# Two SBUF tiles instead of four PSUM banks as accumulators of a gathered weighted sum

## The chip, the cores and the metric

The kernel runs on one core of one Trainium2 chip. The metric is the device time in microseconds (us) of one execution. Five engines work side by side on a core and meet through semaphores: TensorE (PE in the profile), VectorE (DVE), ScalarE (ACT), GpSimd (POOL) and the sync engine (SP), which here only issues DMAs. Matrix products land in PSUM, which has 8 banks of 2 KB in each of the 128 partitions; the other data of the engines lies in SBUF.

## The reference, cut to what matters

The model has two layers over 512 latent and 256 context tokens of width 1024. Each layer mixes tokens (attention beside a recurrence) and then every token goes through a mixture of many small experts (PEER). It is this second part that the change touches. For each block of 128 tokens:

```python
q = (hb @ wq).reshape(n, PEER_HEADS, 2, PEER_HALF)
s = einsum('thpk,hpnk->thpn', q, keys)             # 8 heads, 2 sides, 128 keys
s1, i1 = top_k(s[:, :, 0], 16); s2, i2 = top_k(s[:, :, 1], 16)
...                                                # top 16 of the 256 sums of pairs
eidx = take_along_axis(cidx, pos, axis=-1)         # 8 x 16 = 128 experts for a token
gw = softmax(sc)
a = einsum('thkd,td->thk', u_tab[eidx], hb)        # a gathered row of 1024 against the token
w = gelu(a) * gw
out = einsum('thk,thkd->td', w, v_tab[eidx])       # weighted sum of 128 gathered rows
```

So each token needs 128 rows of the table `u` and 128 rows of the table `v`, each row 1024 numbers of 4 bytes, picked by its own routing. Layer 0 does this for 768 tokens, layer 1 for 512.

## The kernel before, in words

Everything is in float32. The gather is `stage_peer_gather`, run once in each layer, over token tiles of 128 tokens, one token on each partition: 6 tiles in layer 0 and 4 in layer 1. A tile has 128 slots (8 heads by 16 experts). One indirect DMA for a slot brings, for each of the 128 tokens, its own row of the table: 128 rows of 4 KB, 512 KB in all, into one place of a ring of 16 (`rows`, the name `ring` in the code). GpSimd issues these DMAs (L1393). It reads the expert numbers from the SBUF tile `expert` and builds the transfer from them.

The work goes in turns of 128 slots. A *u turn* of a tile takes 128 dot products: VectorE multiplies a gathered tile of rows with the tokens, which TensorE had turned into PSUM, and sums along the row (L1589). A *v turn* takes the weighted sum: VectorE multiplies the gathered rows with a weight for each token and adds that to an accumulator (L1595), or, for the first two slots, which start the accumulators, only multiplies (L1593). There are two accumulators, for even and for odd slots, `acc(0)` and `acc(1)`, so that a step never reads what the step just before it is writing. The order of the turns is u0, u1, v0, u2, v1, ... and at the end v of the last but one tile and v of the last tile. It is the same in both engines' programs, since both are written out from the list `turns`.

While VectorE is in the u turn of tile t it also does the routing of tile t+1: after every fourth slot one of 32 steps of `route` (maxima, indices, a 2048 wide comparison of candidates, softmax). The last tile's u turn has no routing, and v turns have none. Below, the u turns with routing are called *routed*; the last u turn of a layer and the two v turns after it are *unrouted*.

The order around the change is set by semaphores. GpSimd waits until the slot of the ring is free (`consumed`), VectorE until the rows have landed (`fetched`) and until its own step before the last is complete. After a v turn ScalarE copies the first accumulator to `y_tok` (L1440), VectorE adds the second (L1558), TensorE turns the sum into PSUM banks where the accumulators were (L1414), and VectorE adds it to the residual stream (L1567). For the last two v turns of a layer this chain stands between the turns; for the others it is done in the middle of the next u turn.

Two other places of the kernel are spoken of below, since they show how VectorE and GpSimd get on: the norm (`stage_norm`, L391 and L399), and the recurrence of layer 1 (`stage_s5_scan`), where GpSimd multiplies tiles in SBUF (L2110) while VectorE works (L2047).

Of the kernel before, what the change touches and what calls it, by code (L numbers as in the profile page):

```python
# [20 lines left out]
P = 128  # L21
D = 1024
# [1301 lines left out]
def stage_peer_gather(nc, g, layer, hi, lo, scores_d, n, spans):  # L1324
# [9 lines left out]
    with ExitStack() as stack:  # L1334
        a = Arena(nc, stack)
# [20 lines left out]
        ring = a.sb("rows", [P, RING, D])  # L1356
        junk = a.sb("junk", [P, 2, D])
        y_tok = a.sb("y_tok", [P, D])
        (loaded, ident_ready, score_loaded, score_used, routed, soft_in, soft_out, turned, dotted, gelued, weighed,
         mixed, half_kept, summed, y_turned, added, own_v) = a.sem(  # L1360
            "loaded", "ident_ready", "score_loaded", "score_used", "routed", "soft_in", "soft_out", "turned",
# [5 lines left out]
        ps = g.ps  # L1367
        H, ACC = 0, 4 * BANK
# [2 lines left out]
            return ps[:, H + (t % 2) * D:H + (t % 2 + 1) * D]  # L1371

        def acc(half):
            return ps[:, ACC + half * D:ACC + (half + 1) * D]

        @block.sync
        def _(sp):
# [48 lines left out]
        @block.scalar  # L1426
        def _(act):
            def soft(t):
                act.wait_ge(soft_in, t + 1)
                nc.scalar.activation(gate[:, t], gate[:, t], ACT.Exp).then_inc(soft_out, 1)  # L1430

            def gelu(t):
                act.wait_ge(dotted, t + 1)
                nc.scalar.activation(weight[:, t], dots[:, t], ACT.Gelu).then_inc(gelued, 1)

            def keep_half(t):
                act.wait_ge(mixed, t + 1)
                if t:
                    act.wait_ge(y_turned, t)
                nc.scalar.copy(y_tok[:], acc(0)).then_inc(half_kept, 1)  # L1440

            nc.scalar.copy(ident_r[:], g.ident[:]).then_inc(ident_ready, 1)
            soft(0)
            for kind, t in turns:
                if kind == "u":
                    if t + 1 < NT:
                        soft(t + 1)
                    gelu(t)
                else:
                    keep_half(t)  # L1450

        @block.vector
        def _(dve):
# [102 lines left out]
            def sum_halves(t):  # L1556
                dve.wait_ge(half_kept, t + 1)
                nc.vector.tensor_tensor(y_tok[:], y_tok[:], acc(1), ALU.add).then_inc(summed, 1)  # L1558
# [16 lines left out]
            for i, (kind, t) in enumerate(turns):  # L1575
# [6 lines left out]
                for s in range(SLOTS):  # L1582
                    at = i * SLOTS + s
                    row = ring[:, at % RING, :]
                    dve.wait_ge(fetched[at % RING], 16 * (rounds + at // RING + 1))
                    if at >= 2:
                        dve.wait_ge(consumed, at - 1)
                    if kind == "u":
                        last = nc.vector.tensor_tensor_reduce(  # L1589
                            out=junk[:, s % 2], in0=row, in1=tile_h(t), scale=1.0, scalar=0.0, op0=ALU.mult,  # L1590
                            op1=ALU.add, accum_out=dots[:, t, s:s + 1])
                    elif s < 2:
                        last = nc.vector.tensor_scalar(acc(s % 2), row, weight[:, t, s:s + 1], None, ALU.mult)  # L1593
                    else:
                        last = nc.vector.scalar_tensor_tensor(  # L1595
                            out=acc(s % 2), in0=row, scalar=weight[:, t, s:s + 1], in1=acc(s % 2),
                            op0=ALU.mult, op1=ALU.add)
                    last.then_inc(consumed, 1)
                    if kind == "u":
                        if t + 1 < NT and s % STRIDE == STRIDE - 1:  # L1600
                            route(t + 1, s // STRIDE)
                        if t >= 1 and s == 6:
                            weigh(t - 1)
                        if t >= 2 and s == 10:
                            sum_halves(t - 2)
                        if t >= 2 and s == 14:
                            add_y(t - 2)
                    elif t == NT - 2 and s == 6:
                        weigh(NT - 1)
# [579 lines left out]
def peer(nc, g, layer, t0, until=99):  # L2189

    n = T - t0
    spans = [(0, LAT, CTX, 0)] + ([(LAT, T, 0, 1)] if t0 == 0 else [])
    with ExitStack() as stack:
        a = Arena(nc, stack)
        scores_d = nc.dram_tensor(f"scores{layer}", (n // P, P, 2 * PEER_H, KEYS), F32).ap()
        with ExitStack() as inner:
            b = Arena(nc, inner)
            hi = b.sb("h_hi", [P, DK, n], F32R)
            lo = b.sb("h_lo", [P, DK, n], F32R)
            with ExitStack() as scope:  # L2200
                c = Arena(nc, scope)
                q_t = c.sb("peer_q", [P, 2 * PEER_H, n])
                wq = g.d["peer_wq"][layer].rearrange("(k p) n -> p k n", p=P)
                blocks = column_blocks(0, channel_units(q_t, 2 * PEER_H))
                with ExitStack() as early:
                    room = Arena(nc, early).sb("peer_wq_in", [P, W_RING * DK * W_COLS])
                    ring = [q_t[:].rearrange("p k t -> p (k t)")[:, r * DK * BANK:(r + 1) * DK * BANK]
                            .rearrange("p (k c) -> p k c", k=DK) for r in range(2)]
                    stage_norm(nc, g, layer, 1, t0, hi, lo, room, wq, blocks, latents_first=True,
                               later=None if layer else ([(1, 2), (1, 3)], ring))  # L2210
                    stage_project_split(nc, g, "peer_wq", hi, lo, wq, blocks, room)
                stage_scores(nc, g, layer, q_t, scores_d, n)
            if until >= 7:
                stage_peer_gather(nc, g, layer, hi, lo, scores_d, n, spans)
# [190 lines left out]
```

## Time and profile before

| | us |
|---|---|
| median of 3 runs | 5947.49 (5940.05 to 5950.68) |
| the profiled execution | 5947.1 |
| its span | 5945.2 |
| VectorE busy | 4635.3 (78%) |
| GpSimd busy | 2712.2 (46%) |
| VectorE, dot products L1589, 1280 of them | 1495.9 |
| VectorE, weighted sums L1595, 1260 of them | 1534.7 |
| GpSimd, gathers L1393, 2560 of them | 1224.2 + 1208.4 |

The times of the table come from one profiled execution, except for the first line. The span runs from the first to the last instruction of the program; the 1.9 us around it are in the execution's own time. Two things have to be kept in mind. Instructions on VectorE overlap at their ends, so that the duration that the profile gives for one is longer than the distance from its start to the start of the next. And a GpSimd gather in the profile is the building of the transfer; the transfer itself goes on afterwards and is told by its landing.

### The profile page before, as it was taken

To read this page: it belongs to the slowest core of one execution; us is meant where nothing else is said; L and a number is where in the kernel's file an instruction comes from. 1 tells how busy PE (TensorE), PEld (TensorE's weight loads), DVE (VectorE), ACT (ScalarE), POOL (GpSimd) and SP (SyncE) were. 2 spreads that over 40 slices of the span, in tenths; PEclk is the share of its full clock that TensorE was granted. 3 is DMA by queue.
4 is the path that set the end of the run, shared out by engine and by line. 5 is a ranking of instruction groups with operands and counts; after the bars stand their busy time and mean duration, and the time that the engine had idled before them with its cause. 6 is when DMAs were issued, how large, how long until landed. Compare 5 with 4: busy or idle time off the path is not lost. (4 is left out here: it accounts for less than half of the span.)

```text
span 5945.2 us, 34963 instructions
## 1 busy us (share of the span) xinstructions
PE 1851.9 (31%) x9653; PEld 1332.5 (22%) x9653; DVE 4635.3 (78%) x7521; ACT 686.9 (12%) x973; POOL 2712.2 (46%) x2768
## 2 busy tenths in 40 slices
PE   6987888900000000000000089677670000000001
PEld 5854875800000000000000054433360000000001
DVE  3145753189999999999999813699329999999998
ACT  2124221100000000000000113444110000000000
POOL 0000320045676676767777400154005567677774
PEclk8978988955555555555555589888885555555555
DMA  4111011168999999999999610111127899999997
GB/s 150 50 58 61 5 29 64 64 241 318 379 389 402 350 409 343 410 374 372 410 409 409 268 39 1 31 46 46 66 73 310 318 358 409 376 370 409 409 409 281
DMA packets 477615, 1473.71 MB, mean 248 GB/s; under 512 B 55510, under 2 KB 124876, under 8 KB 474860
## 3 DMA queue, kind: packets, MB, share of 16 engines
q0 software_dynamic: 368640, 1342.34, 58.0%
q1 hardware_dynamic: 104336, 120.65, 6.2%
q10 hardware_dynamic: 4444, 8.48, 0.4%
q8 instruction: 77, 1.26, 0.1%
q14 instruction: 118, 0.97, 0.0%
HBM read 1458.72 MB, written 12.58 MB: 247 GB/s over the span
## 5 line engine op out<-in xcount | busy, mean ns | idle before, releaser
L1393 POOL DMA_INDIRECT rows<-peer_u,expert x1280 | 1224.2, 956 | 1282.9 <-DVE expert L1540 729.7
L1595 DVE SCALAR_TENSOR_TENSOR banks<-rows,weight,banks 128x1024 f32<-128x1024 f32 x1260 | 1534.7, 1284 | 5.8 <-DMA rows<-peer_v,expert 5.7
L1589 DVE CUSTOM_DVE_ANT_0 junk<-rows,banks 128x1024 f32<-128x1024 f32 x1280 | 1495.9, 1213 | 31.0 <-DMA rows<-peer_u,expert 19.0
L1393 POOL DMA_INDIRECT rows<-peer_v,expert x1280 | 1208.4, 944 | 461.6 <-issue 230.1
L1414 PE MATMUL banks<-ident,y_tok 128*128 128x128 f32 x80 | 19.7, 427 | 3088.0 <-DVE y_tok L1558 3088.0
L1414 PEld LDWEIGHTS banks<-ident,y_tok 128*128 128x128 f32 x80 | 15.7, 224 | 3090.7 <-DVE y_tok L1558 3090.7
L2110 POOL TENSOR_TENSOR prods<-s,cos 128x512 f32<-128x512 f32 x64 | 81.1, 1267 | 646.0 <-DVEq L2095 646.0
L1004 POOL TENSOR_TENSOR z<-expo,keep_k 128x384 f32<-128x384 f32 x28 | 30.8, 1106 | 644.2 <-ACT expo L980 644.2
L1407 PE MATMUL banks<-ident_r,h_hi 128*128 128x128 f32 x80 | 33.6, 420 | 529.6 <-DVEq L1611 516.1
L1440 ACT COPY y_tok<-banks 128x1024 f32<-128x1024 f32 x10 | 10.1, 1012 | 1575.8 <-DVEq L1611 1575.8
L1970 PE MATMUL banks<-u_t,b_t 128*128 128x512 f32 (+1 forms) x256 | 126.6, 654 | 105.1 <-DVEq L2074 104.1
L1430 ACT ACTIVATE gate<-gate 128x128 f32<-128x128 f32 x10 | 3.1, 310 | 1341.4 <-DVE gate L1518 1341.4
L1407 PEld LDWEIGHTS banks<-ident_r,h_hi 128*128 128x128 f32 x80 | 26.5, 331 | 530.4 <-DVEq L1611 516.5
L741 DVE TENSOR_REDUCE neg_max<-banks 128x1 f32<-128x768 f32 (+1 forms) x80 | 68.1, 851 | 85.5 <-PE banks L700 85.5
L472 PE MATMUL banks<-h_hi,peer_wq_hi 128*128 128x512 f32 (+1 forms) x384 | 119.1, 364 | 26.1 <-DVE peer_wq_lo L501 22.1
L1982 PE MATMUL banks<-prods,c_t 128*128 128x512 f32 x256 | 120.8, 615 | 9.2 <-POOL prods L2110 9.2
L501 DVE TENSOR_TENSOR peer_wq_lo<-peer_wq_in,peer_wq_hi 128x2048 fp32r<-128x2048 f32 x16 | 36.5, 2292 | 107.9 <-ACT peer_wq_hi L519 107.9
L1259 DVE SCALAR_TENSOR_TENSOR x_t<-banks,mod,x_t 128x512 f32<-128x512 f32 (+1 forms) x24 | 15.2, 659 | 131.4 <-PE banks L1247 131.4
L472 PE MATMUL banks<-h_hi,peer_wq_lo 128*128 128x512 f32 (+1 forms) x384 | 117.1, 359 | 0.0
L472 PE MATMUL banks<-h_lo,peer_wq_hi 128*128 128x512 f32 (+1 forms) x384 | 117.1, 359 | 0.0
L1465 DVE MAX8 best<-score 128x8 f32<-128x128 f32 x160 | 34.8, 279 | 103.6 <-DMA score<-scores 103.4
L1072 DVE TENSOR_TENSOR pairs<-banks,masks 128x1024 f32<-128x1024 f32 x48 | 58.5, 1218 | 66.2 <-PE banks L1122 66.2
(367 smaller groups left out, 5565.5 us busy)
## 6 DMA issues: line engine op xcount, KB each, us to landing
rows<-peer_u,expert POOLq DMA_INDIRECT x1280, 9.5
rows<-peer_v,expert POOLq DMA_INDIRECT x1280, 10.2
peer_wq_in<-peer_wq SPq DMA_DIRECT2D x16, 1024.0 KB, 5.3
ada_ring<-ada_w SPq DMA_DIRECT2D x32, 512.0 KB, 3.9
y_t<-ev_w_in SPq DMA_DIRECT2D x12, 1024.0 KB, 5.3
ada_ring<-ada_w SPq DMA_DIRECT2D x6, 2048.0 KB, 9.3
scores<-score_out SPq DMA_DIRECT2D x10, 1024.0 KB, 3.9
score<-scores SPq DMA_DIRECT2D x10, 1024.0 KB, 7.8
```

The lines of the kernel that those rows point to most:

```text
L472: last = nc.tensor.matmul(ps[0:m, at + b0:at + b1], w[:, b % RING, k, place:place + m], h[:, k, t0 + b0:t0 + b1], start=start, stop=stop)
L501: nc.vector.tensor_tensor(of_block(w_lo, b), of_block(w_raw, b), of_block(w_hi, b).bitcast(F32), ALU.subtract).then_inc(lo_ready, 1)
L741: nc.vector.tensor_reduce(neg_max[:, u % 2], scores_at(u, 0, n), AX.X, ALU.max, negate=True).then_inc(max_ready, 1)
L1072: nc.vector.tensor_tensor(pairs[:, n % 2], ps[:, GRAM + (n % 2) * 1024:GRAM + (n % 2) * 1024 + 1024], masks[:], ALU.mult).then_inc(pairs_r ...
L1393: pool.indirect_dma_start(out=ring[:, at % RING, :], out_offset=None, in_=tables[kind == "v"], in_offset=bass.IndirectOffsetOnAxis(ap=expe ...
L1407: nc.tensor.matmul(out, hi[:, k, t * P:(t + 1) * P], ident_r[:], start=True, stop=False)
L1414: last = nc.tensor.transpose(ps[:, ACC + k * P:ACC + (k + 1) * P], y_tok[:, k * P:(k + 1) * P], g.ident[:])
L1589: last = nc.vector.tensor_tensor_reduce(out=junk[:, s % 2], in0=row, in1=tile_h(t), scale=1.0, scalar=0.0, op0=ALU.mult, op1=ALU.add, accu ...
L1595: last = nc.vector.scalar_tensor_tensor(out=acc(s % 2), in0=row, scalar=weight[:, t, s:s + 1], in1=acc(s % 2), op0=ALU.mult, op1=ALU.add)
L1970: last = nc.tensor.matmul(ps[:, BU + part * 1024 + lo:BU + part * 1024 + hi], b_t[:, part, unit], u_t[:, j, lo:hi], start=True, stop=True)
L1982: last = nc.tensor.matmul(out, c_t[:, which, unit], prods[:, n % 2, c], start=(i == 0 and d == 0 and c == 0), stop=(i == 3 and d == 1 and ...
L2110: last = nc.gpsimd.tensor_tensor(prods[:, b, c], s[:, b, part, CTX:T], table[:, b, CTX:T], ALU.mult)
```

## The change

The two accumulators become a new SBUF tile of 128 partitions by 2 by 1024 numbers (8 KB in each partition). Every line that names `acc` now reads and writes that tile: L1593 and L1595 on VectorE (the accumulator is both an input and the output of L1595), L1440 on ScalarE and L1558 on VectorE. TensorE's turned sum (L1414) stays in the PSUM banks that the accumulators used. No instruction is added, removed or moved on any engine, and no wait is changed.

```diff
@@ stage_peer_gather
         ring = a.sb("rows", [P, RING, D])
         junk = a.sb("junk", [P, 2, D])
         y_tok = a.sb("y_tok", [P, D])
+        sums = a.sb("row_sums", [P, 2, D])
...
         def acc(half):
-            return ps[:, ACC + half * D:ACC + (half + 1) * D]
+            return sums[:, half]
```

## Rows read from the trace of the kernel before

**Rows 1.** The page: costliest groups, and the DMA queues.
```profile
L1393 POOL DMA_INDIRECT rows<-peer_u,expert x1280 | 1224.2, 956 | 1282.9 <-DVE expert L1540 729.7
L1595 DVE SCALAR_TENSOR_TENSOR banks<-rows,weight,banks 128x1024 f32<-128x1024 f32 x1260 | 1534.7, 1284 | 5.8 <-DMA rows<-peer_v,expert 5.7
L1589 DVE CUSTOM_DVE_ANT_0 junk<-rows,banks 128x1024 f32<-128x1024 f32 x1280 | 1495.9, 1213 | 31.0 <-DMA rows<-peer_u,expert 19.0
L1393 POOL DMA_INDIRECT rows<-peer_v,expert x1280 | 1208.4, 944 | 461.6 <-issue 230.1
...
q0 software_dynamic: 368640, 1342.34, 58.0%
```

**Rows 2.** Stretches: a routed u turn, a v turn, an unrouted v turn.
```profile
core 0: us, PE busy (x) PEld busy (x) DVE busy (x) ACT busy (x) POOL busy (x), PEclk, DMA share, GB/s
...
2521.00:2721.00 200.00, 5.28 (x24) 5.09 (x24) 199.79 (x472) 3.67 (x4) 128.93 (x133) 0.50 0.96 357
2723.00:2875.00 152.00, 0.00 (x0) 0.00 (x0) 152.00 (x128) 0.00 (x0) 114.33 (x123) 0.50 1.02 408
3042.00:3207.00 165.00, 0.00 (x0) 0.00 (x0) 162.99 (x129) 0.16 (x1) 120.23 (x129) 0.50 1.03 410
```

**Rows 3.** Timeline, start of a v turn: start, length, work; merged where alike.
```profile
2722.39 0.29 DVE L1547 TENSOR_TENSOR gate<-gate,gate_sum 128x128 f32<-128x128 f32 x1
...
2722.48 1.01 POOL L1393 DMA_INDIRECT rows<-peer_v,expert  x1 [0.31 <-issue]
2722.68 2.47 DVE L1593 TENSOR_SCALAR banks<-rows,weight 128x1024 f32<-128x1024 f32 x2
...
2725.06 6.05 DVE L1595 SCALAR_TENSOR_TENSOR banks<-rows,weight,banks 128x1024 f32<-128x1024 f32 x5
...
2726.72 0.94 POOL L1393 DMA_INDIRECT rows<-peer_v,expert  x1 [0.31 <-issue]
2727.96 0.94 POOL L1393 DMA_INDIRECT rows<-peer_v,expert  x1 [0.30 <-issue]
```

**Rows 4.** Issue to landing of the gathers from 2723 to 2740 us.
```profile
DMA to landing us min/median/max: 5.7/5.9/6.3
```

**Rows 5.** The same from 2822 to 2875 us, end of that v turn.
```profile
DMA to landing us min/median/max: 9.5/10.3/12.1
```

**Rows 6.** The same from 3043 to 3207 us, an unrouted v turn.
```profile
DMA to landing us min/median/max: 17.5/18.9/19.9
```

**Rows 7.** Timeline, two wide routing steps of u turns.
```profile
1977.77 2.29 DVE L1481 TENSOR_TENSOR cand<-cand,best_key 128x2048 f32<-128x2048 f32 x1
1978.46 2.40 POOL L1393 DMA_INDIRECT rows<-peer_u,expert  x1 [0.30 <-issue]
...
2621.08 2.27 DVE L1504 TENSOR_TENSOR cand<-best 128x2048 f32<-128x2048 f32 x1
2621.35 2.82 POOL L1393 DMA_INDIRECT rows<-peer_u,expert  x1 [0.30 <-issue]
```

**Rows 8.** One line, L1393: duration in ns min/median/max.
```profile
L1393 POOL DMA_INDIRECT rows<-peer_u,expert x1280: 932/937/2822, 1254.1 to 5551.2; - x183
L1393 POOL DMA_INDIRECT rows<-peer_v,expert x1280: 932/937/2452, 1636.0 to 5883.9; - x183
```

**Rows 9.** Timeline of the recurrence of layer 1.
```profile
3827.11 1.26 POOL L2110 TENSOR_TENSOR prods<-s,cos 128x512 f32<-128x512 f32 x1 [472.49 <-DVEq L2095]
3827.12 2.08 DVE L2047 SCALAR_TENSOR_TENSOR phase<-whole,phase 128x768 f32<-128x768 f32 x1
...
3828.34 3.21 POOL L2110 TENSOR_TENSOR prods<-s,sin 128x512 f32<-128x512 f32 x2
```

**Rows 10.** One line each, L2047 and L2110: duration in ns min/median/max.
```profile
L2047 DVE SCALAR_TENSOR_TENSOR phase<-whole,phase x32: 957/2069/2075, 3811.9 to 4154.2; 128x768 f32<-128x768 f32 x32
L2110 POOL TENSOR_TENSOR prods<-s,sin x64: 1262/1278/1997, 3828.3 to 4178.3; 128x512 f32<-128x512 f32 x64
```

**Rows 11.** One line each, L391 and L399, norm: duration min/median/max.
```profile
L391 DVE SCALAR_TENSOR_TENSOR x_n<-x_t,gs,banks x56: 473/743/748, 58.4 to 4296.4; 128x512 f32<-128x512 f32 x32, 128x256 f32<-128x256 f32 x24
L399 DVE SCALAR_TENSOR_TENSOR h_lo<-x_n,mod,h_hi x56: 477/745/751, 60.5 to 4298.0; 128x512 fp32r<-128x512 f32 x32, 128x256 fp32r<-128x256 f32 x24
```

**Rows 12.** One line, L749, attention: duration min/median/max.
```profile
L749 DVE TENSOR_SCALAR probs<-probs,inverse x80: 352/620/621, 372.8 to 3750.9; 128x768 f32<-128x768 f32 x64, 128x256 f32<-128x256 f32 x16
```

**Rows 13.** Timeline within an unrouted v turn.
```profile
3050.64 0.93 POOL L1393 DMA_INDIRECT rows<-peer_v,expert  x1 [0.30 <-issue]
3050.68 0.28 DVE L1553 TENSOR_TENSOR weight<-weight,gate 128x128 f32<-128x128 f32 x1
```

**Rows 14.** Timeline from an unrouted v turn to the last one.
```profile
5737.93 1.01 ACT L1440 COPY y_tok<-banks 128x1024 f32<-128x1024 f32 x1 [165.53 <-DVEq L1611]
...
5744.51 2.47 DVE L1593 TENSOR_SCALAR banks<-rows,weight 128x1024 f32<-128x1024 f32 x2
```

## The prediction

> **What bounds the kernel now.** I read the page first, for who is busy in the gather. VectorE's dot products and weighted sums, 1495.9 and 1534.7 us, are the largest groups and have hardly any idle time ahead of them, 31.0 and 5.8 us; GpSimd issues 2560 gathers in 2433 us of busy time, and the DMA queue of the gathers moves 1342 MB [rows 1]. That looks like a kernel bound by VectorE, but the page averages over stages, so I asked for stretches. In a routed u turn and in the v turn after it VectorE is busy all the time (199.79 of 200 and 152.00 of 152 us). But in the v turn the DMA queues are at 408 GB/s, and in an unrouted v turn, where they are at 410 GB/s, the same 128 steps take some 165 us instead of 152 [rows 2]. 410 GB/s is a ceiling: 512 KB by it is 1.28 us for a slot, and 165 / 128 = 1.29 us is what the turn shows. So three rates stand close together, and their order matters:
> - VectorE: five merged steps take 6.05 us and one lasts 1.284, so starts are (6.05 - 1.28) / 4 = 1.19 us apart [rows 1, 3];
> - GpSimd: a gather starts every 2727.96 - 2726.72 = 1.24 us when it is free to, 0.94 of work and 0.30 of issue [rows 3];
> - the transfers: 1.29 us.
> A v turn after a routed u turn runs at VectorE's 1.19 only because it begins with a full ring. In the routed turn a slot takes 201 / 128 = 1.57 us, landing takes 5.9 us, so 4 of 16 slots are in flight and 12 are ready [rows 2, 4]. That is 16 x 1.19 - 5.9 = 13.2 us in hand. In the turn GpSimd falls behind by 128 x 0.05 = 6.4 us and the landing grows from 5.9 to 12.1, by 6.2 us [rows 4, 5]: 0.6 us is left at its end. The reserve is just used up. In the unrouted turns there is none, with 18.9 us from issue to landing [rows 6].
>
> **Part 1: the duration of a step on VectorE.** Before, L1595 has one input and the output in PSUM; now all are in SBUF. The nearest pair in the trace are two instructions of the same kind with a scalar from SBUF, 512 numbers: L391 takes its second input from PSUM, 743 ns, and L399 takes all from SBUF, 745 ns [rows 11]. I take nothing for 1280 steps; the bounds are 0.1 us either way, what an odd copy could cost or save. The Trainium skill (VectorE: DVE Perf Modes, the errata section) gives a fixed 58 cycles from SBUF and 120 from PSUM, by which a step would be shorter by 62 cycles, 65 ns; the pair just named does not show it. Even a shorter step has little to win: the 0.6 us in hand at the end of each of the 6 v turns that follow a routed u turn, 4 us in all, since in the others the transfers set the pace already. The first two steps of a v turn (L1593, 20 in all, one input) may go at two numbers a cycle: 768 numbers take 620 ns in L749 against 957 in a step with two inputs [rows 10, 12], so 1.28 may become some 0.75. That is 20 x 0.5 = 10 us at most, on an engine that waits for rows later in the same turn: nothing.
>
> **Part 2: the read port.** This is the part that decides. VectorE's step now has two tensor inputs in SBUF, the rows and the accumulator. I looked for such instructions beside gathers. Two wide routing steps are of that kind, and the gather that meets them takes 2.40 and 2.82 us instead of 0.937: in both it ends 0.80 to 0.82 us after VectorE's instruction (1977.77 + 2.29 = 1980.06 against 1980.86, and 2623.35 against 2624.17) [rows 7]. The longest gathers of the whole trace are these, 2822 ns in u turns, and 2452 where the gather was for a v turn but issued in a routed u turn [rows 8]. The small L1547 shows the same to scale: 1.01 us, ending 0.81 after it [rows 3]. So a gather needs something from SBUF about 0.12 us after its start, waits for the end of VectorE's instruction, and then has 0.81 us to go. That something can only be the expert numbers. In L1595 of before none of the gathers in v turns is held: the accumulator came from PSUM. The instruction kind of the change is seen to do it in the recurrence: L2047 takes 2.08 us instead of 0.957 while GpSimd's multiply holds, and then GpSimd's next one takes 1.997 instead of 1.262 [rows 9, 10]. Both sides wait for whoever came first. The Trainium skill (SBUF — State Buffer, Who interferes with whom) says that a VectorE instruction with two SBUF inputs contends with a GpSimd instruction that reads SBUF; these rows agree.
>
> Now the price. In a v turn VectorE's steps follow at 1.19 us with at most 1.19 - 1.05 = 0.14 us between one reading and the next (1.05 is 1024 numbers at (2270 - 957) / (2048 - 768) = 1.03 ns each [rows 7, 10]). A gather's read that was let through at the end of one step wants the port again 1.24 us later, 0.05 us after the end of the next. It may slip through the gap once or twice, each time 0.05 later, and then it hits the following step and waits for its end. If it never slips through, there is a row for every second step, 2.38 us; if always, 1.24, and the transfers' 1.29 is the pace.
> - As long as rows are ready, VectorE goes on at 1.19 and GpSimd delivers, at worst, every 2.38. With 16 in the ring and 5.9 us to landing, n = 16 + (1.19 n - 5.9) / 2.38 gives n = 27 steps in 32 us.
> - Then VectorE waits for rows, and its gaps grow. The pace S lies between 1.29 and 2.38. For a read that comes at any point of S, the port is taken with a chance of 1.19 / S and then for half of 1.19 on average: S = 1.24 + 1.19 x 0.595 / S, so S = 1.66. I take that; it lies nearer to the lower end, as a waiting VectorE leaves the port free.
> - Six v turns after routed u turns (v0 to v3, v0 and v1): 32 + 101 x 1.66 = 200 us against 152.5, +47 each, +285.
> - The last v turn of each layer starts after the chain of copy, add and turning, 5744.51 - 5737.93 = 6.6 us, in which the ring fills [rows 14]: 27 steps at 1.29 and 101 at 1.66 are 203 us against 159 (165 less about 6 landed in that pause), +44, twice, +88.
> - The v turns after an unrouted u turn have no ready rows. VectorE starts a step as each lands, 1.29 apart, and a read due 1.24 after the last comes just ahead of the end of a step and passes there. That can stay as it is (0) or fall into the pace of 1.66 (+47). Half of it, twice: +48.
> - The chain itself (copy and add from SBUF) I take at nothing, by the 2 ns of rows 11.
> The sum is +421 us. From the profiled execution's 5947.1, which is the median to within 0.4 us, that is 6368; I say 6370. With S = 1.29 everywhere after the reserve, it is 32 + 101 x 1.29 = 162, +10 six times: 6007. With 2.38 it is +120 six times, 35 + 240 - 159 = +116 twice and 128 x 2.38 - 165 = +140 twice: 7180.
>
> **The rivals.**
> *The two engines fall into step, 5985 us.* If GpSimd's read, with the handing over of the port, keeps VectorE's next step back by 0.05 us or more, then VectorE's own pace becomes 1.24, and the read always arrives in time. Each of the six v turns takes 128 x 1.24 = 159 us, +6.5, in all +39, and the unrouted ones stay with the transfers. For it: both sides queue fairly [rows 9]. Against it: L1553, a small instruction with two SBUF inputs that started 0.04 us after a gather, shows its usual 0.28 us, so the read held it by little [rows 13]. The point from which it decides is 1.24 - 1.19 = 0.05 us of delay.
> *The steps do not hold GpSimd, and the time is not slower, 5943 us.* The rows would then be of wide routing steps only, and a step shorter by the 65 ns above would win the 4 us in hand. It decides if a gather is never lengthened beside L1595. Against it stand rows 7 to 10. The Trainium skill speaks for it in the same section: it infers that two-input instructions leave descriptor generation alone, since they take only the read side of the pair; rows 7 disagree.
> *VectorE never lets go, some 7200 us.* If the port stays taken from one step to the next, gathers move only when VectorE is out of rows, in bunches, or every second step at best: the upper end above. For it: lengths of 1.28 at distances of 1.19 overlap by 0.09. Against it: that overlap need not be in the reading.
>
> **How the numbers follow.** The forecast has 0.52, the engines in step 0.28, not held 0.12, never lets go 0.08. Within 0.2% (12 us), which a measurement of this kernel cannot tell from no change, falls most of the third, 0.10, and 0.02 goes to faster; slower has 0.88. The forecast's own range is 6250 to 6600. The whole range reaches down to the engines in step, 5965, and up to 6600; it leaves out the rest.
>
> **What would show it.** In the new profile: L1595's duration stays near 1.28 (part 1). The gathers of v turns have a mean well above 0.94, near 1.3 to 1.7, with most of the excess in ends 0.81 us after a step of VectorE; those of u turns stay at 0.956. VectorE's idle time ahead of L1595 grows from 5.8 to about 400 us and is ended by landings; the time from issue to landing in v turns falls to 4 to 6 us, and the GB/s there falls from 408 to some 320. In step, instead: gathers barely longer, VectorE's steps 1.24 apart, no idle time. I am wrong if gathers in v turns stay at 0.944, or if VectorE's steps themselves get longer by more than 0.05 us.

## The result, and the profile after

Before 5943.47 us (median of 10 runs), after 5962.41 us (10 runs, 5957.43 to 5967.73): a ratio of 1.0031, 95% interval 1.0021 to 1.0041. The change costs 18.9 us, 0.31%, and the interval leaves out 1. The forecast of 6370 us was far off, and the time lies 2.6 us below the lower end of the whole range, 5965; what happened is the rival in which the two engines fall into step. The profiled execution of after has a span of 5959.0 us and took 5960.9 us.

The costliest groups of the page, in the columns of [rows 1]. All lines stand one lower than before.

```profile
L1394 POOL DMA_INDIRECT rows<-peer_u,expert x1280 | 1228.1, 959 | 1296.0 <-DVE expert L1541 728.4
L1596 DVE SCALAR_TENSOR_TENSOR row_sums<-rows,weight,row_sums 128x1024 f32<-128x1024 f32 x1260 | 1574.1, 1309 | 6.2 <-DMA rows<-peer_v,expert 5.9
L1590 DVE CUSTOM_DVE_ANT_0 junk<-rows,banks 128x1024 f32<-128x1024 f32 x1280 | 1490.2, 1213 | 25.8 <-DMA rows<-peer_u,expert 17.4
L1394 POOL DMA_INDIRECT rows<-peer_v,expert x1280 | 1232.2, 963 | 441.1 <-issue 367.9
```

The forecast's two marks are missing. The gathers of the v turns have a mean of 0.963 us, not 1.3 to 1.7 (0.944 before), and VectorE waits 6.2 us ahead of its weighted steps, not 400. The group that grew most is the weighted step itself, 1574.1 us of 1260 against 1534.7. The gathers of v turns grew by 23.8 us, more than half of it in the two v turns right behind an unrouted u turn: there 109 and 106 of the 128 gathers last longer than 0.96 us, most of them because they come just ahead of a step's end and wait some 0.04 us for it. Those turns are not longer by it.

Stretches of after: a v turn, the unrouted u turn behind it, the unrouted v turn behind that.

```profile
core 0: us, PE busy (x) PEld busy (x) DVE busy (x) ACT busy (x) POOL busy (x), PEclk, DMA share, GB/s
2731.00:2889.00 158.00, 0.00 (x0) 0.00 (x0) 157.93 (x129) 0.31 (x1) 119.00 (x127) 0.50 1.03 409
2889.00:3049.00 160.00, 1.97 (x8) 1.57 (x8) 154.78 (x265) 1.04 (x1) 120.88 (x129) 0.50 1.03 409
3049.00:3215.00 166.00, 0.00 (x0) 0.00 (x0) 162.78 (x131) 0.31 (x1) 127.00 (x129) 0.50 1.03 409
```

Against [rows 2]: the v turn fills 158 us instead of 152, with VectorE busy throughout and the transfers at 409 GB/s, 408 before; the unrouted v turn is as it was. The u turn between them is shorter than before. Turn by turn, from VectorE's first start to its last end:

| turns | before, us | after, us | difference |
|---|---|---|---|
| six v turns after a routed u turn | 152.6 | 157.6 | +5.0 each, +30.0 |
| unrouted u turn, layer 0 | 166.2 | 159.9 | -6.3 |
| unrouted u turn, layer 1 | 166.3 | 160.8 | -5.5 |
| the other twelve | 158.9 to 200.9 | each within 0.4 | +0.2 in all |

The first three rows make +18.2 us, the medians' difference to within 0.7. (The two profiled spans differ by 13.8: in that of after the first turn began 6.6 us earlier, in stages that the change doesn't touch, and the stretch between the layers took 2.2 us more.)

Why a v turn takes 157.6 is seen in the timeline of after: start, length, engine and line, merged where instructions follow without idle time.

```profile
2738.75 12.51 DVE L1596 SCALAR_TENSOR_TENSOR row_sums<-rows,weight,row_sums 128x1024 f32<-128x1024 f32 x10
2740.05 0.94 POOL L1394 DMA_INDIRECT rows<-peer_v,expert  x1 [0.31 <-issue]
2741.30 0.94 POOL L1394 DMA_INDIRECT rows<-peer_v,expert  x1 [0.30 <-issue]
...
2746.27 0.94 POOL L1394 DMA_INDIRECT rows<-peer_v,expert  x1 [0.30 <-issue]
2747.51 0.94 POOL L1394 DMA_INDIRECT rows<-peer_v,expert  x1 [0.30 <-issue]
```

VectorE's ten steps start (12.51 - 1.32) / 9 = 1.243 us apart. The gathers start (2747.51 - 2740.05) / 6 = 1.243 apart, and the first of them stands 2740.05 - (2738.75 + 1.243) = 0.06 us behind the start of a step. The whole turn looks so: by the single records of the trace, 117 or 118 of its 127 distances between steps are 1.235 to 1.247 us, 1.242 in the mean, and 110 to 114 of some 118 gathers stand 0.058 to 0.066 us behind a step's start, whereas in before they drifted past the steps by 0.05 a step. VectorE's pace has become GpSimd's. Five steps of a turn are 1.196 apart, two behind the short ones below and three behind the late gather below, until a gather has drifted to that place again; with the two short steps that gives +5.0 and not 6.5, 128 steps at 0.05.

Once in a v turn a gather comes late, when GpSimd had to wait for a free slot of the ring:

```profile
2795.86 8.61 DVE L1596 SCALAR_TENSOR_TENSOR row_sums<-rows,weight,row_sums 128x1024 f32<-128x1024 f32 x7
...
2797.17 0.94 POOL L1394 DMA_INDIRECT rows<-peer_v,expert  x1 [0.30 <-issue]
2798.84 1.59 POOL L1394 DMA_INDIRECT rows<-peer_v,expert  x1 [0.73 <-DVE row_sums L1596]
2800.74 0.94 POOL L1394 DMA_INDIRECT rows<-peer_v,expert  x1 [0.30 <-issue]
```

It starts 2798.84 - 2798.35 = 0.49 us into a step, takes 1.59 us and ends at 2800.43, 0.80 us after the end of that step (2798.35 + 1.28 = 2799.63), just like the held gathers of [rows 7]. Three gathers later the 0.06 us are back. So a gather that comes in the middle of a step is held, as forecast; in these turns that happens about once in 128.

One line each of after: duration in ns as min/median/max, first and last start.

```profile
L1596 DVE SCALAR_TENSOR_TENSOR row_sums<-rows,weight,row_sums x1260: 1271/1318/1335, 1653.7 to 5916.4; 128x1024 f32<-128x1024 f32 x180
L1594 DVE TENSOR_SCALAR row_sums<-rows,weight x20: 745/752/754, 1652.4 to 5759.3; 128x1024 f32<-128x1024 f32 x20
```

A step that a gather keeps back lasts 1.318 us; the same step with no gather beside it lasts 1.279 (run e3 below, 1.284 in before). The first two of a turn last 0.752, which was estimated at 0.75.

What is given back: since VectorE is slower, more rows are ready when a v turn ends. The times from issue to landing from 2836 us to the end of that turn:

```profile
DMA to landing us min/median/max: 8.3/9.1/10.1
```

In [rows 5] they had grown to 12.1 us. The last rows of the six turns now land 5.0 to 6.7 us before VectorE uses them, and did so by 0.1 to 0.9 before. After the last such turn of a layer comes the unrouted u turn, bound by transfers, and it uses them up: -6.3 and -5.5 us.

### The profile page after: what moved, and what is told of

It is laid out like the page before. It is cut to its first block and busy times, and to the rows that moved or that the text cites. A ratio compares the mean times of both kernels' runs of the same rounds, so it can differ in the third digit from the quotient of the medians.

```text
span 5959.0 us, 34963 instructions
## 1 busy us (share of the span) xinstructions
PE 1847.7 (31%) x9653; PEld 1329.1 (22%) x9653; DVE 4657.9 (78%) x7521; ACT 687.4 (12%) x973; POOL 2739.9 (46%) x2768
## 5 line engine op out<-in xcount | busy, mean ns | idle before, releaser
L1394 POOL DMA_INDIRECT rows<-peer_u,expert x1280 | 1228.1, 959 | 1296.0 <-DVE expert L1541 728.4
L1596 DVE SCALAR_TENSOR_TENSOR row_sums<-rows,weight,row_sums 128x1024 f32<-128x1024 f32 x1260 | 1574.1, 1309 | 6.2 <-DMA rows<-peer_v,expert 5.9
L1394 POOL DMA_INDIRECT rows<-peer_v,expert x1280 | 1232.2, 963 | 441.1 <-issue 367.9
```

The source lines that it names most:

```text
L1394: pool.indirect_dma_start(out=ring[:, at % RING, :], out_offset=None, in_=tables[kind == "v"], in_offset=bass.IndirectOffsetOnAxis(ap=expe ...
L1596: last = nc.vector.scalar_tensor_tensor(out=acc(s % 2), in0=row, scalar=weight[:, t, s:s + 1], in1=acc(s % 2), op0=ALU.mult, op1=ALU.add)
```

## Experiments

Times are device microseconds, the run before beside them from the same chip. Where no interval is given it is one profiled run of the kernel; the before of 5943.19 is a median of nine runs, the others are single runs. The ten runs of before span 12 us, so a difference of a few microseconds between single runs says nothing, and the turns in the traces are what is compared. The diffs show the lines that matter, with ... where lines are left out. L1596 and L1394 stand some lines lower where lines were added.

### Which operand does it: output or second input

One kernel has only the output in SBUF, the other only the second input (`acc_p` is the old PSUM region).

```diff
 e1_out_sbuf (the first two slots go to PSUM too, and the slots are not summed up)
-    out=acc(s % 2), in0=row, scalar=weight[:, t, s:s + 1], in1=acc(s % 2),
+    out=acc(s % 2), in0=row, scalar=weight[:, t, s:s + 1], in1=acc_p(s % 2),
...
 e2_in_sbuf (L1440 and L1558 read acc_p as well; not summed up either)
+    out=acc_p(s % 2), in0=row, scalar=weight[:, t, s:s + 1], in1=acc(s % 2),
...
```

> Only the output of a weighted-sum step lies in SBUF; its second input stays in PSUM, where the first two slots put their products (so the slots are not summed up). Theory 1, GpSimd's read of the expert numbers keeps the step back through the port of the second SBUF input: with one SBUF tensor input there is nothing to keep back, steps start 1.19 us apart, a v turn after a routed u turn lasts 152.6 us, GpSimd's gathers drift against the steps, time as before, 5943 to 5950. Theory 2, SBUF accumulators make a step 0.05 us longer by themselves, by the write: 1.24 apart, 157.6 us, 5962.

> The mirror of it: the second input of a weighted-sum step lies in SBUF, its output in PSUM (the slots are not summed up). Theory 1: two SBUF tensor inputs, so the step is kept back: 1.24 us apart with a GpSimd gather starting at a fixed 0.06 us after each step's start, v turn 157.6 us, time as with the change, 5960 to 5965. Theory 2 by the write: 1.19 us, 152.6 us, 5943 to 5950; theory 2 by the read cannot be told from theory 1 here.

Measured: 5943.43 us for the output alone (before 5937.72), 5964.73 for the input alone (before 5937.72). The timeline of the first, in the middle of a v turn:

```profile
2039.30 13.19 DVE L1599 SCALAR_TENSOR_TENSOR row_sums<-rows,weight,banks 128x1024 f32<-128x1024 f32 x11
2039.55 0.93 POOL L1397 DMA_INDIRECT rows<-peer_v,expert  x1 [0.30 <-DVE row_sums L1599]
...
2048.24 0.94 POOL L1397 DMA_INDIRECT rows<-peer_v,expert  x1 [0.30 <-issue]
```

(13.19 - 1.28) / 10 = 1.19 us a step, gathers drifting (0.25 us behind a step at 2039.55, 0.61 at 2048.24), turn 152.6 us: as before the change, though this single run is 5.7 us slower. And the second:

```profile
2039.46 11.29 DVE L1599 SCALAR_TENSOR_TENSOR banks<-rows,weight,row_sums 128x1024 f32<-128x1024 f32 x9
2039.52 0.94 POOL L1397 DMA_INDIRECT rows<-peer_v,expert  x1 [0.31 <-issue]
...
2048.24 0.94 POOL L1397 DMA_INDIRECT rows<-peer_v,expert  x1 [0.30 <-issue]
```

(11.29 - 1.33) / 8 = 1.245 us, the gather 0.06 us behind a step, turn 157.9 us. The second SBUF input does all of it; where the result is written leaves the turn as it was.

### Is a step slower by itself, or by the gathers

SP brings the rows of the v turns with plain transfers, so that GpSimd has nothing to do there; the control has the accumulator in PSUM.

```diff
 e3_sp_sbuf (accumulator in SBUF), e4_sp_psum (in PSUM)
+    sp.wait_ge(consumed, at - RING + 1)
+    sp.dma_start(ring[:, at % RING, :], g.d["peer_v"][layer, s * P:(s + 1) * P, :])\
+        .then_inc(landed_v[at % RING], 16)
...
```

> Accumulators in SBUF, but the transfers of the v turns are plain DMAs of 128 neighbouring rows issued by SP (not the routed rows), so GpSimd reads nothing in v turns but for the first 16 slots of the next u turn. Theory 1: steps start 1.19 us apart as long as rows are ready, with no 1.24 anywhere but in the last 16 steps of a turn. Theory 2 (slower by itself): 1.24 us in the whole turn. The time is not compared with before, since the transfers are others, but with the next kernel: theory 1 gives the same within 2 us, theory 2 some 5 us for each of 6 turns, +30.

> The same plain transfers by SP with the accumulators in PSUM, the control of the one before (not the routed rows). Both theories: steps 1.19 us apart while rows are ready.

Measured: 5976.71 and 5969.13 us. With no gathers beside them the steps with two SBUF inputs are 1.196 us apart all through the turn (152.1 us), and never 1.24, while the transfers go on at 398 GB/s: the slowing is the doing of GpSimd's gathers, not of the rows as they land. The duration of the steps of e3:

```profile
L1615 DVE SCALAR_TENSOR_TENSOR row_sums<-rows,weight,row_sums x1260: 1273/1279/1286, 1656.0 to 5932.0; 128x1024 f32<-128x1024 f32 x180
```

The two totals were expected within 2 us of each other and are 7.6 apart, but they don't compare the accumulators: the control's v turns are longer, 160.4 to 162.5 us, as VectorE waits 7 to 9 us for SP's transfers at their end, where GpSimd already issues the next turn's gathers. In e3 the first of them is held, as follows.

One thing nobody had expected. Each such v turn of e3 still meets one gather, the first of the next u turn:

```profile
2141.36 25.19 DVE L1615 SCALAR_TENSOR_TENSOR row_sums<-rows,weight,row_sums 128x1024 f32<-128x1024 f32 x21
...
2149.39 17.98 POOL L1409 DMA_INDIRECT rows<-peer_u,expert  x1 [162.08 <-DVE row_sums L1615]
```

It takes 17.98 us, past 15 steps, and ends 0.8 us after the last step of the turn. It is so in all six turns (17.97 to 17.98), and the u turn behind waits about 6 us for rows. In e4 the same gather takes 0.94 us. So back to back steps with two SBUF inputs can keep a waiting gather for long.

### A faster step: a constant in place of the weight

```diff
 e5_imm_sbuf (accumulator in SBUF), e6_imm_psum (in PSUM)
-    out=acc(s % 2), in0=row, scalar=weight[:, t, s:s + 1], in1=acc(s % 2),
+    out=acc(s % 2), in0=row, scalar=0.0078125, in1=acc(s % 2),
```

> Accumulators in SBUF, and the weight of a step is a constant in the instruction instead of a number in SBUF (so the sum is not the weighted one), which should bring the steps to 1.14 us apart, as the dot products are. Theory 1 (in step): GpSimd's next read is now due 1.24 - 1.14 = 0.10 us after the step's boundary instead of 0.05. If what a read keeps VectorE back (0.05 to 0.08 us by the phase in the changed kernel) is less than that, the two fall out of step: gathers wait for whole steps, rows come at 1.6 to 2.4 us, v turns of 190 to 270 us, and the kernel gets far slower, 6300 to 6900. Theory 2 (a step is 0.05 us longer by itself): 1.19 us apart, v turn 152.6 us, 5945. If the hold can stretch to 0.10: 1.24 apart and 5962.

> The constant weight with the accumulators in PSUM, control of the one before. Steps 1.14 us apart; GpSimd is not held; the reserve of ready rows runs out before the end of a v turn, so it is no shorter than some 152 us, and the time stays at 5940 to 5947 by both theories.

Measured: 6110.19 and 5938.38 us (before 5943.19). The timeline of e5, the same stretch:

```profile
2038.92 18.24 DVE L1596 SCALAR_TENSOR_TENSOR row_sums<-rows,row_sums 128x1024 f32<-128x1024 f32 x16
2038.97 1.97 POOL L1394 DMA_INDIRECT rows<-peer_v,expert  x1 [0.30 <-issue]
2041.24 1.96 POOL L1394 DMA_INDIRECT rows<-peer_v,expert  x1 [0.30 <-issue]
2043.51 1.97 POOL L1394 DMA_INDIRECT rows<-peer_v,expert  x1 [0.30 <-issue]
```

Steps (18.24 - 1.22) / 15 = 1.135 us apart, gathers 1.97 us long and 2.27 apart: two steps for each. This is the forecast's picture, out of step, one row for every second step while the ring lasts; then VectorE waits and the gathers mix short and long. The v turns take 168 to 180 us, except those with no rows in hand, which stay at 165.4. The expectation (6300 to 6900, v turns of 190 and more) was too high; one line of e5 tells why:

```profile
L1394 POOL DMA_INDIRECT rows<-peer_v,expert x1280: 932/976/2452, 1631.1 to 6059.2; - x183
```

The median gather lasts 0.976 us, though the held ones last 1.97. Once VectorE waits for rows, most gathers come just ahead of a step's end, wait some hundredths of a microsecond, and the median distance between steps is the transfers' 1.28. The control shows none of it: its faster step wins nothing, since the transfers bound the turn (151.9 to 152.5 us).

### Does the pace follow GpSimd's

Half rows (256 KB a slot) take the transfers out of the way; each row is read twice over.

```diff
 e7_half_sbuf (accumulator in SBUF), e8_half_psum (in PSUM)
...
-    out=ring[:, at % RING, :], out_offset=None, in_=tables[kind == "v"],
+    out=ring[:, at % RING, 0:D // 2], out_offset=None, in_=tables[kind == "v"],
-    row = ring[:, at % RING, :]
+    row = ring[:, at % RING, 0:D // 2].unsqueeze(1).to_broadcast([P, 2, D // 2])
...
```

> Accumulators in SBUF, and each gather brings half a row (256 KB for a slot instead of 512), which VectorE reads twice, so its steps keep their 1024 numbers (not the routed rows). The transfers now take 0.64 us for a slot and bound nothing; GpSimd's 1.24 and VectorE's pace do. Theory 1 and the theory that the reserve and the unrouted turns swallowed part of the loss: against the next kernel the 6 v turns after routed u turns lose 5.0 us each as before, 30 us, and the rest about nothing, since GpSimd's 1.24 is the pace of the unrouted turns in both: the following unrouted u turn gives back up to 6 us in each layer. If the step costs 0.05 us everywhere: 10 v turns by 6.4, 64 us.

> The half rows with the accumulators in PSUM, control of the one before. Unrouted turns at GpSimd's pace: 128 x 1.24 = 159 us instead of 165; routed pairs at VectorE's 354 us; about 5943 - 2 x 2 x 6 = 5920.

Measured in six and four runs: 5926.0 us, ratio to before 0.9971 (0.9958 to 0.9983), and 5886.93, ratio 0.9907 (0.989 to 0.9923). The control was expected at 5920 and came out 33 us below: only its v turns right behind an unrouted u turn go at GpSimd's pace (159.7 and 160.1 us), while its unrouted u turns and last v turns begin with rows in hand and take 152.3 to 153.2. The SBUF kernel is 39.1 us behind its control, and its timeline tells why it is more than the 30 expected:

```profile
2039.19 10.08 DVE L1599 SCALAR_TENSOR_TENSOR row_sums<-rows,weight,row_sums 128x1024 f32<-128x1024 f32 x8
2039.27 0.95 POOL L1397 DMA_INDIRECT rows<-peer_v,expert  x1 [0.30 <-DVE row_sums L1599]
...
2045.52 0.95 POOL L1397 DMA_INDIRECT rows<-peer_v,expert  x1 [0.30 <-DVE row_sums L1599]
```

Here a gather starts every (2045.52 - 2039.27) / 5 = 1.250 us, and VectorE's steps are (10.08 - 1.32) / 7 = 1.251 apart. VectorE took on GpSimd's new period to 1 ns. The six v turns take 158.6 us against 152.6 (+36), the last one of layer 1 5.8 us more, of layer 0 5.3; the unrouted u turns give back 2.7 and 2.9, the v turns behind them 0.2 and 0.7: +41 in all.

### Where does the step break: GpSimd slower, VectorE faster

First a small clear on GpSimd after each gather of a v turn, meant to slow its pace past what VectorE would follow.

```diff
 e9_slow_sbuf, e10_slow_psum (control)
...
+    nc.gpsimd.memset(pad[:, 0:4], 0.0).then_inc(padded, 1)
```

> As with the change (accumulators in SBUF), and GpSimd clears 4 columns of a spare tile after each gather of a v turn, so its own period grows from 1.24 to some 1.35 to 1.40 us. Theory 1 (in step by a narrow window): the next read is now due 0.15 to 0.20 us after a step's boundary, past the 0.06 at which it sat in the changed kernel; it is held to the end of the step, rows come every second step (2.39 us) while rows are ready, v turns go to 170 to 200 us, time 6080 to 6200. If VectorE could be kept back by any amount: steps at GpSimd's new period of 1.35 to 1.40 us, v turn 173 to 179 us, and no gather longer than 1.1 us.

> The same slower GpSimd with the accumulators in PSUM, control of the one before. Nothing holds a gather; the supply is 1.35 to 1.40 us for a slot, so the reserve of 13 us is gone after 60 to 80 steps: v turns of 155 to 165 us after routed u turns, 173 to 179 in the unrouted ones, 5980 to 6040.

Measured: 5961.72 and 5944.81 us (before 5939.15). The edit missed its aim of 1.35 us and more, and both times fell short of what was expected: the clear of 4 columns takes 0.12 us and lies in the 0.30 us between two gathers, of which 0.19 are left; the period is 1.249 us, and VectorE follows it, with the gather 0.07 us behind its start.

Then VectorE's side, with a narrower step.

```diff
 e11_w1008 (0:1008), e12_w984 (0:984); the columns left out are not summed up
-    out=acc(s % 2), in0=row, scalar=weight[:, t, s:s + 1], in1=acc(s % 2),
+    out=acc(s % 2)[:, 0:984], in0=row[:, 0:984], scalar=weight[:, t, s:s + 1], in1=acc(s % 2)[:, 0:984],
```

> As with the change, but a weighted-sum step covers 1008 of the 1024 columns (the last 16 are not summed up), so its own distance is 1.18 us instead of 1.196. To be in step VectorE has to be kept back by 0.063 instead of 0.047 us, with the gather starting 0.08 instead of 0.064 us after the step. Theory 1: still in step at 1.24, v turns 157.6 us, time 5958 to 5964, although each step has less to do. Theory 2 (0.05 us longer by itself): 1.226, v turns 155.6 us.

> The same with 984 columns (40 are not summed up): own distance 1.154 us, so 0.089 us to be kept back and a gather starting 0.105 us after the step. The constant-weight steps showed gathers missed from 0.05 us on, and their reading starts some 0.05 us earlier, since they fetch no weight: the window of a step with a weight should end at 0.09 to 0.10. Theory 1: out of step, gathers of 1.96 us at every second step at first, v turns of 165 to 180 us, time 6050 to 6150: a step with 2% less to do makes the kernel 2% slower. Theory 2: 1.20 us apart, v turn 153 us, 5945.

Measured: 5961.82 and 6094.73 us (before 5939.15). At 1008 columns the engines are in step: 1.24 us apart, gathers 0.08 us behind a start, v turns 157.3 to 157.6 us, although the step by itself takes 1.18 (those that no gather keeps back are 1.178 to 1.181 us apart, and 1.153 to 1.155 at 984 columns). At 984 they are not:

```profile
2039.47 17.50 DVE L1596 SCALAR_TENSOR_TENSOR row_sums<-rows,weight,row_sums 128x984 f32<-128x984 f32 x15
2039.57 1.94 POOL L1394 DMA_INDIRECT rows<-peer_v,expert  x1 [0.30 <-DVE row_sums L1596]
2041.81 0.94 POOL L1394 DMA_INDIRECT rows<-peer_v,expert  x1 [0.30 <-issue]
2043.06 1.93 POOL L1394 DMA_INDIRECT rows<-peer_v,expert  x1 [0.30 <-DVE row_sums L1596]
```

A gather 0.10 us behind a step's start is held to its end and takes 1.94 us, the next passes, and so on: two rows in 2043.06 - 2039.57 = 3.49 us, for three steps. The v turns after routed ones take 164 to 180 us. Sixteen columns less leave the time as it is, forty less make it 133 us longer: less work on VectorE, a slower kernel.

Then the clear large enough to count.

```diff
 e13_slower_sbuf, e14_slower_psum (control)
+    pad = a.sb("pad", [P, 160])
...
+    nc.gpsimd.memset(pad[:], 0.0).then_inc(padded, 1)
```

> The first try to slow GpSimd changed its period by 6 ns only, since a clear of 4 columns hid in the 0.30 us between gathers. Now it clears 160 columns after each gather of a v turn, for a period of about 1.35 to 1.45 us; accumulators in SBUF. Theory 1 (in step by a narrow window): the read is due 0.15 to 0.25 us after a boundary and is held to the step's end; gathers of 1.8 us at every second step while rows are ready, v turns of 175 to 200 us, time 6080 to 6200. If VectorE could be kept back by any amount: steps at GpSimd's new period, no gather above 1.1 us, v turns of 173 to 185 us.

> The same slower GpSimd with the accumulators in PSUM, control: no gather is held, steps 1.19 us apart until the ready rows are gone, then GpSimd's period; v turns of 157 to 170 us after routed u turns, 173 to 185 in the unrouted ones, 5990 to 6060.

Measured: 6384.38 us against 5999.30 (before 5940.97). GpSimd's period is 1.354 us in the control, whose v turns after routed ones take 159.0 to 159.4 us and those right behind an unrouted u turn 166.4 and 166.9, where 173 to 185 was expected. With the accumulator in SBUF:

```profile
2061.16 18.02 DVE L1601 SCALAR_TENSOR_TENSOR row_sums<-rows,weight,row_sums 128x1024 f32<-128x1024 f32 x15
...
2063.66 1.98 POOL L1395 DMA_INDIRECT rows<-peer_v,expert  x1 [0.17 <-DVE row_sums L1601]
2065.64 0.24 POOL L1402 MEMSET pad<- 128x160 f32 x1
2066.05 1.98 POOL L1395 DMA_INDIRECT rows<-peer_v,expert  x1 [0.17 <-DVE row_sums L1601]
```

A gather for every 2.39 us, twice 1.196, and v turns of 190 to 207 us. The runs' expectation (6080 to 6200) was too low. The total is near the 6370 forecast for the change itself, but this is another kernel: its GpSimd is 0.11 us slower per gather, and over its control it costs 385 us, not 421.

The steps of e13 also show how long a gather can keep one back:

```profile
L1601 DVE SCALAR_TENSOR_TENSOR row_sums<-rows,weight,row_sums x1260: 1275/1284/1352, 1658.8 to 6339.9; 128x1024 f32<-128x1024 f32 x180
```

The longest lasts 1.352 us, 0.07 more than the median; its gather starts 0.096 us behind it.

### Few gathers

GpSimd brings every fourth row of a v turn, SP the others.

```diff
 e15_quarter_sbuf, e16_quarter_psum (control)
...
-    for s in range(SLOTS):
+    for s in range(0, SLOTS, 1 if kind == "u" else 4):
...
```

> Accumulators in SBUF; in v turns GpSimd gathers every fourth slot only, and SP brings the other three as plain transfers of neighbouring rows (not the routed ones). A gather is then alone, some 4.8 us after the last, and comes at any point of a step. Theory 1 as it stands: it is held to the end of that step, 1.1 us more at most, rows are ready all the same, steps stay at 1.19 us, v turns of 152 to 158 us. What the kernel with SP's transfers showed (a lone gather held for 15 steps, 17.97 us, six times of six) would, if it is the rule for a lone gather, give gathers of up to 18 us here, VectorE out of rows after each, v turns of 200 us and more.

> The same split between GpSimd and SP with the accumulators in PSUM, control: no gather above 1.1 us, steps 1.19 us apart, v turns of 152 to 162 us.

Measured: 6255.0 us against 5978.76 (before 5940.97). In the control no gather of a v turn is longer than 0.952 us. The timeline with the accumulator in SBUF:

```profile
2050.37 18.48 POOL L1410 DMA_INDIRECT rows<-peer_v,expert  x1 [3.05 <-DVE row_sums L1618]
...
2077.01 1.74 POOL L1410 DMA_INDIRECT rows<-peer_v,expert  x1 [4.45 <-DVE row_sums L1618]
2081.80 1.74 POOL L1410 DMA_INDIRECT rows<-peer_v,expert  x1 [3.04 <-DVE row_sums L1618]
2086.58 18.48 POOL L1410 DMA_INDIRECT rows<-peer_v,expert  x1 [3.04 <-DVE row_sums L1618]
```

All three start 0.35 us into a step. Two are served at the end of that step, the third not before VectorE has run out of rows, 14 steps later. VectorE then idles, 6.5 to 7.8 us (about 4 at the end of most turns), three gathers pass unhindered, and the pattern begins anew. The v turns take 185 to 190 us, between what was expected of the two cases (152 to 158, 200 and more). So the long hold of e3 is no accident of one place. Why the third gather isn't served at a step's end like the first two is open; no run tells.

## Why the prediction was wrong

- **What bounds the kernel** was read rightly: the three rates 1.19, 1.24 and 1.29 us lie close together, and the reserve of a v turn is just used up. That reserve is also what gives 12 us back, which the forecast didn't draw from it.
- **Part 1** held but for one term. e1 shows that the output in SBUF leaves the pace at 1.19, e3 that steps with all in SBUF are 1.196 us apart, 5 ns from before. The short L1594 came out at 0.752 us as estimated, but not at "nothing": a v turn now ends with rows to spare, so it is shorter by the 1 us or so that its two short steps save. The Trainium skill (VectorE: DVE Perf Modes, the errata section) gives 58 cycles from SBUF and 120 from PSUM, by which the prediction estimated a step 65 ns shorter; e3's 1.196 disagrees.
- **Part 2, the mechanism** held: the second SBUF input (e2) makes a step and a gather exclude each other, a gather in the middle of a step ends 0.81 us after it, and out of step GpSimd delivers a row for every second step (e5, e13). That it is the expert numbers which the gather has to read is the prediction's inference; no run separates it. The Trainium skill (SBUF — State Buffer, Who interferes with whom) infers for the two-input `tensor_tensor` that it leaves descriptor generation alone; rows 7 disagree, and so do, for the two-input instruction of this change, the 1.97 and 1.98 us gathers of e5 and e13.
- **The step that failed is the choice between out of step and in step.** Part 2 supposed that a gather let through at the end of one step would "slip through the gap once or twice", each time 0.05 us later, and then hit the following step, so that VectorE's pace stayed at 1.19. The rival named the right condition, "0.05 us of delay", and the prediction spoke against it with rows 13: L1553, 0.04 us behind the start of a gather, has its usual 0.28 us. That row can't show it. There the gather starts 0.04 us ahead of the instruction. In after what counts is how far behind a step's start the gather starts, by the single records of the trace: at 0 to 0.009 us behind a step's start (eight steps) the next step comes after 1.195 to 1.197 us, as if alone, and the same for gathers up to 0.01 ahead (eight more), at 0.03 after 1.213 to 1.218, at 0.064 after 1.243, at 0.08 after 1.259. The hold grows with the gather's distance from the step's start, and what was asked is whether it reaches 0.05. It does: 1.243 - 1.196 = 0.047 us. That is also what keeps the two together: had VectorE gained on GpSimd, the gather would stand further behind and hold the step longer. A row at a place where there is no hold was read as its absence. Rows 9 and 10, where both sides wait for whoever came first, weighed the other way, and in step got 0.28 against 0.52.
- **The condition itself** is narrowed down by the runs. By how much GpSimd's period exceeds VectorE's own pace, and what came:

| kernel | GpSimd | VectorE by itself | difference, us | in step |
|---|---|---|---|---|
| after | 1.243 | 1.196 | 0.047 | yes |
| e9 | 1.249 | 1.196 | 0.053 | yes |
| e7 | 1.250 | 1.196 | 0.054 | yes |
| e11 | 1.243 | 1.18 | 0.06 | yes |
| e12 | 1.243 | 1.155 | 0.09 | no |
| e5 | 1.243 | 1.135 | 0.108 | no |
| e13 | 1.354 | 1.196 | 0.158 | no |

 (1.18 and 1.155 are measured and are also 1.196 less 16 and 40 columns at the 1.03 ns of the prediction.) A gather up to 0.08 us behind a step's start keeps the step back, one at 0.10 is held itself (e12). The longest hold of a step in any run is the 0.07 us of e13. So the lock bridges a difference of 0.063 us and not one of 0.09; the change, at 0.047, stands inside by at least 0.016.
- **The sizes.** In step was priced at +39 us: right in the rule, 128 steps at GpSimd's pace. It measured +18.2. Five steps of a turn aren't in step and the first two are short (+5.0 in place of +6.5), and the prediction said that the unrouted turns "stay with the transfers", where the u turns give back 11.8. That is true of the unrouted v turns only. The forecast's own terms were too high as well. The kernels out of step whose GpSimd keeps its 1.243 are e5 and e12: e5's six v turns are 23 us longer than its control's in the mean (forecast +47), the last ones of a layer 18 and 17 (+44), and those right behind an unrouted u turn 0 (+24 each, as a half chance). In all that is +172 over the control for e5 and +156 over before for e12, not +421. What failed there is "a read that comes at any point of S": the gathers collect just ahead of a step's end, and from the 29th step on the pace is 1.42 us in e5 and 1.41 in e12, not 1.66. Only e13, with its slower GpSimd, comes near (1.61 us; 190.0 to 199.5 us a turn against 159.0 to 159.4, a mean of +37), and its +385 beside the forecast's +421 is luck.
- **The other rivals.** Not held: fell, with the late gathers of after and the 1.97 us gathers of e5. VectorE never lets go: not in this kernel, but e3 and e15 show that it occurs, where gathers come singly.

## What to carry to other kernels

When two engines exclude each other for a moment in each of their periods and the periods are close (here 0.047 to 0.063 us apart), first ask whether they lock, the faster taking on the period of the slower, before working out how often they would collide: here the lock cost the difference of the periods (+5.0 us a turn), the collisions whole instructions (+20 to +37 a turn). A row from a place where the effect need not occur is no evidence against it; only a row in which it would stand out is. And such a pair is fragile: with VectorE's side faster it broke apart, at forty columns less work and 133 us more time.

## What was not expected of the hardware

- A VectorE step with two SBUF inputs that fetches its weight from SBUF waits for a gather that starts 0.03 to 0.08 us after it (in after 1.318 us long instead of the 1.279 of e3), the longer the later the gather starts, and not at all for one that starts at 0 to 0.009. Its pace followed GpSimd's at 1.243, 1.249 and 1.250 us. With a constant instead of the weight (e5) a gather 0.05 us behind the step's start is already held. That the weight's fetch is what delays the step's claim on the port is an inference and wasn't measured by itself.
- The weight from SBUF costs 1.196 - 1.135 = 0.06 us a step (e3 against e5).
- A lone gather can be kept waiting for 14 to 15 back to back steps: 17.98 us in e3, 0.86 us after a step's start, and 18.48 in e15, 0.35 after one, where others at the same 0.35 wait for one step only.
- `tensor_scalar` from SBUF to SBUF takes 0.752 us for 1024 numbers (after), against 1.282 into PSUM (before).
